# Where the layer norm of the output blocks is done in a four-layer decoder trunk

### Which function is being tuned?

```python
z = x @ w_in + b_in
xr, gr, cb, cc, ch, gc, g_rnn, g_conv = jnp.split(z, SPLITS, axis=-1)
xr_c, c4_new = _causal_dwconv(c4_buf, xr, conv4_w)
xr_c = xr_c + conv4_b
hs, hT = _rglru(xr_c, h0, reset, w_rg_a, b_rg_a, w_rg_x, b_rg_x, rg_lambda)
y_rnn = (hs * jax.nn.silu(gr)) @ w_rnn_out
v, c3_new = _causal_dwconv(c3_buf, cc * ch, conv3_w)
y_conv = (cb * v * jax.nn.silu(gc)) @ w_conv_out
m = jax.nn.sigmoid(g_rnn) * y_rnn + jax.nn.sigmoid(g_conv) * y_conv
out = m @ w_out
x = _layernorm(ALPHA * x + out, ln_g, ln_b)
```

```python
mu = jnp.mean(xf, axis=-1, keepdims=True)
var = jnp.mean(jnp.square(xf - mu), axis=-1, keepdims=True)
y = (xf - mu) * lax.rsqrt(var + LN_EPS)
return (y * g.astype(jnp.float32) + b.astype(jnp.float32)).astype(x.dtype)
```

### Which lines change?

VectorE norms a block itself, in two scalar_tensor_tensor passes: (x - mean) * ln_g, then times rstd, plus ln_b. ScalarE's scaling pass and GpSimd's two passes are gone. In a channel step, norm and cast of the block before stand at the head of VectorE's step, ahead of conv4; the cast stood at its end. ScalarE sums the squares of a block in the step in which its residual is added, behind the eviction of 'cc'; before, it did so in the next step, ahead of 'gr'. GpSimd's statistics move with it, behind the xcb cast and the weight loads. In the last stretch, block i-1 is normed behind the residual of block i; before, block i-2 was finished there. The semaphores a_ln, g_af and d_y give way to d_n.

```diff
@@ -428,13 +426,6 @@
                     e.wait_ge(s_tr[i % 2], 16 * min(i // 2, (17 * (DEPTH - 1) + 1 - i % 2) // 2))
                 e.activation(out=xo[:, i % 2, :], in_=home(i), func=AF.Square,
                              accum_out=stat[:, i % 2, 1:2]).then_inc(a_lq, 1)
-
-            def scale_block(i):
-                if i is None:
-                    return
-                e.wait_ge(g_st, i + 1)
-                e.activation(out=home(i), in_=home(i), func=AF.Identity,
-                             bias=stat[:, i % 2, 7:8], scale=stat[:, i % 2, 6:7]).then_inc(a_ln, 1)
 
             def keep_state(s):
 
@@ -492,7 +483,6 @@
                             e.activation(out=sout[:, c, 22:70].rearrange("p (s k) -> p s k", k=3),
                                          in_=s8(flat(n)[:, 896:1024])[:, :, 5:8], func=AF.Identity,
                                          bias=par(l, 0, c)).then_inc(ev["xr"], 1)
-                    sumsq(normed_at(h, c))
                     if c == 0 and h > 0:
                         e.wait_ge(d_m, 8 * h - 1)
                     if s > 1:
@@ -509,7 +499,7 @@
                         e.wait_ge(full, n + m)
                         e.activation(out=cols(cc, t0, m, N), in_=banks(n, m, N), func=AF.Identity,
                                      bias=par(l, 3, c)).then_inc(ev["cc"], 1)
-                    scale_block(normed_at(h, c))
+                    sumsq(block_at(h, c))
 
                     if c > 0:
                         keep_state(s - 1)
@@ -560,14 +550,11 @@
                                          bias=der_b(l, r, j), scale=0.5).then_inc(ev[kind], 1)
                     if j == 0:
                         keep_state(8 * h + 7)
-                    if j < 2:
-                        sumsq(normed_at(h, 8 + j))
-                        scale_block(normed_at(h, 8 + j))
+                    if j == 1:
+                        sumsq(late_block(h))
             first = 17 * (DEPTH - 1) + 8
             for i in range(first, 17 * DEPTH):
                 sumsq(i)
-                if i > first:
-                    scale_block(i - 1)
 
         def der_b(l, r, j):
 
@@ -613,10 +600,24 @@
                                        op0=ALU.mult, op1=ALU.add,
                                        accum_out=stat[:, i % 2, 0:1]).then_inc(ev["o"], 1)
 
+            def norm(i):
+
+                if i is None:
+                    return
+                v, st = home(i), stat[:, i % 2, :]
+                e.wait_ge(g_st, i + 1)
+                if i % 17 == 0:
+                    e.wait_ge(s_gb, 16 * (i // 17 + 1))
+                after(e.scalar_tensor_tensor(out=v, in0=v, scalar=st[:, 2:3], in1=gb[:, 0, :], op0=ALU.add,
+                                             op1=ALU.mult))
+                ordered()
+                e.scalar_tensor_tensor(out=v, in0=v, scalar=st[:, 6:7], in1=gb[:, 1, :], op0=ALU.mult,
+                                       op1=ALU.add).then_inc(d_n, 1)
+
             def cast_block(i):
                 if i is None or i >= 17 * (DEPTH - 1):
                     return
-                e.wait_ge(g_af, i + 1)
+                e.wait_ge(d_n, i + 1)
                 e.wait_ge(a_lq, i + 1)
                 if i >= 2:
                     e.wait_ge(s_tr[i % 2], 16 * (i // 2))
@@ -655,6 +656,8 @@
                 for c in range(NCH):
                     s = 8 * h + c
                     CW = W if odd else XPAD - 3
+                    norm(normed_at(h, c))
+                    cast_block(normed_at(h, c))
                     e.wait_ge(a_xr, s + 1)
                     e.wait_ge(a_xc, s + 1)
                     e.wait_ge(g_h4, s + 1)
@@ -740,14 +743,14 @@
                         e.tensor_tensor(out=qb[:, c, 0:896], in0=cc[:, 0:896], in1=sgc[:, 0:896], op=ALU.mult)
                         e.tensor_tensor(out=s8(qb[:, c, 896:1024]), in0=s10(cc[:, 898:1058])[:, :, 0:8],
                                         in1=s8(sgc[:, 896:1024]), op=ALU.mult).then_inc(d_q, 1)
-                    cast_block(normed_at(h, c))
                 chain(h, 7)
                 for j in range(NCH):
                     b1, b2 = (xc, sg[:, 0, :]) if j % 2 == 0 else (cc, sgc)
                     if j == 0:
                         residual(h, late_block(h))
-                    if 0 < j < 3:
-                        cast_block(normed_at(h, 7 + j))
+                    if j == 0 or j == 2:
+                        norm(normed_at(h, 8 + j // 2))
+                        cast_block(normed_at(h, 8 + j // 2))
                     if by_tile(h, j):
                         e.wait_ge(ev["g2"], EV[(h, "g2", j, NT[odd] - 1)])
                         e.wait_ge(ev["g1"], EV[(h, "g1", j, NT[odd] - 1)])
@@ -776,13 +779,6 @@
                     e.tensor_tensor(out=mb[:, j, 0:W], in0=b1[:, 0:W], in1=b2[:, 0:W], op=ALU.add).then_inc(d_m, 1)
             first, end = 17 * (DEPTH - 1) + 8, 17 * DEPTH
 
-            def finish(i):
-                e.wait_ge(a_ln, i + 1)
-                v = home(i)
-                after(e.tensor_tensor(out=v, in0=v, in1=gb[:, 0, :], op=ALU.mult))
-                ordered()
-                e.tensor_tensor(out=v, in0=v, in1=gb[:, 1, :], op=ALU.add).then_inc(d_y, 1)
-
             def finish_last(i):
 
                 e.wait_ge(ev["o"], i + 1)
@@ -795,13 +791,12 @@
                 ordered()
                 e.wait_ge(g_st, i + 1)
                 e.scalar_tensor_tensor(out=home(i), in0=xc[:, 0:D], scalar=stat[:, i % 2, 6:7], in1=gb[:, 1, :],
-                                       op0=ALU.mult, op1=ALU.add).then_inc(d_y, 1)
+                                       op0=ALU.mult, op1=ALU.add).then_inc(d_n, 1)
 
             for i in range(first, end):
                 residual(NH, i)
-                if i > first + 1:
-                    finish(i - 2)
-            finish(end - 2)
+                if i > first:
+                    norm(i - 1)
             finish_last(end - 1)
 
         def prog_pool(e):
@@ -859,7 +854,7 @@
                 e.wait_ge(ev["o"], i + 1)
                 e.wait_ge(a_lq, i + 1)
                 if i >= 2:
-                    e.wait_ge(a_ln, i - 1)
+                    e.wait_ge(d_n, i - 1)
                 if i == 0:
                     e.wait_ge(d_par, 2)
                 after(e.tensor_scalar(out=st[:, 2:3], in0=st[:, 0:1], scalar1=-1.0 / D, scalar2=0.0, op0=ALU.mult,
@@ -876,17 +871,6 @@
                 ordered()
                 e.tensor_scalar(out=st[:, 7:8], in0=st[:, 6:7], scalar1=st[:, 2:3], scalar2=0.0,
                                 op0=ALU.mult, op1=ALU.add).then_inc(g_st, 1)
-
-            def affine(i):
-                if i is None:
-                    return
-                v = home(i)
-                e.wait_ge(a_ln, i + 1)
-                if i % 17 == 0:
-                    e.wait_ge(s_gb, 16 * (i // 17 + 1))
-                after(e.tensor_tensor(out=v, in0=v, in1=gb[:, 0, :], op=ALU.mult))
-                ordered()
-                e.tensor_tensor(out=v, in0=v, in1=gb[:, 1, :], op=ALU.add).then_inc(g_af, 1)
 
             def first_state(h, c):
 
@@ -927,7 +911,6 @@
                         e.tensor_copy(out=xr[:, 0:3], in_=hist4[:, c, :]).then_inc(g_h4, 1)
                         e.wait_ge(d_v, s)
                         e.tensor_copy(out=ub[:, 0:2], in_=hist3[:, c, :]).then_inc(g_h3, 1)
-                    stats(normed_at(h, c))
                     e.wait_ge(d_cv, s + 1)
                     if s > 0:
                         e.wait_ge(full, GI[last_gate(s - 1)] + 1)
@@ -938,7 +921,6 @@
                         e.tensor_copy(out=xcb[:, 0:896], in_=xc[:, 0:896])
                         e.tensor_copy(out=s8(xcb[:, 896:1024]),
                                       in_=s11(xc[:, 899:1075])[:, :, 0:8]).then_inc(g_xc, 1)
-                    affine(normed_at(h, c))
                     if s > 0:
                         if c > 0:
                             for which in range(3):
@@ -954,6 +936,7 @@
                         for k in range(4):
                             e.dma_start(out=wo[:, 2 * k:2 * k + 2, :].rearrange("p a n -> p (a n)"),
                                         in_=wout[0, k]).then_inc(s_wo, 16)
+                    stats(block_at(h, c))
                     if not odd:
                         e.wait_ge(ev["ch"], EV[(h, "ch", c, 1)])
                         e.tensor_copy(out=hist3[:, c, :], in_=ub[:, 896:898]).then_inc(g_own, 1)
@@ -963,9 +946,8 @@
                 if not odd:
                     first_state(h, 7)
                 for j in range(NCH):
-                    if j < 2:
-                        stats(normed_at(h, 8 + j))
-                        affine(normed_at(h, 8 + j))
+                    if j == 1:
+                        stats(late_block(h))
                     if j == 0:
                         for which in range(3):
                             load_unit(unit(h, 7, which) + NSLOT)
@@ -1043,7 +1025,7 @@
                 load_late(q)
```

(6 more changed lines are left out.)

### What does the profiler show before the change?

The page is one execution under the profiler, slowest core; times in us unless marked ns, Lnnn a source line. Parts: engine busy times, 40 slices in busy tenths (PEclk is TensorE's granted clock), DMA queues, the critical chain, the costliest instruction groups (busy, mean ns, idle before and its releaser), DMA issues.

```text
span 2706.2 us, 41530 instructions; the slowest of 8 cores (2703.8 to 2706.2 us)
## 1 busy us (share of the span) xinstructions
PE 2662.0 (98%) x14208; PEld 1386.2 (51%) x14208; DVE 1668.0 (62%) x1485; ACT 1363.0 (50%) x1657; POOL 1100.1 (41%) x1239
## 2 busy tenths in 40 slices
PE   7999999999999999999999999999999999999997
PEld 3444455565444455556544445555654444555564
DVE  4773378833788238873388824876348872577626
ACT  4662276721667236761277614676136751476513
POOL 2220056610465306651056621755006651366403
PEclk9999999999999999999999999999999999999999
DMA  8846335582467945567346692565725669154642
GB/s 164 134 70 107 60 69 104 103 145 48 77 111 119 173 76 87 100 116 129 54 86 107 117 182 49 96 117 100 131 39 95 121 118 179 32 108 81 118 100 86
DMA packets 125627, 277.87 MB, mean 103 GB/s; under 512 B 61808, under 2 KB 61808, under 8 KB 124912
## 3 DMA queue, kind: packets, MB, share of 16 engines
q0 software_dynamic: 50112, 182.74, 44.2%
q1 hardware_dynamic: 75312, 92.47, 12.2%
HBM read 407.19 MB, written 37.32 MB: 164 GB/s over the span
## 4 chain that ended last, share of the span: by engine, by line
PE 90%; issue 4%; DVE 3%; ACT 1%; DMA 1%; POOL 0%; DVEq 0%; POOLq 0%; ACTq 0%
PE ps L338 80%; PE ps L364 8%; PE ps L351 1%; DVE ub L691 1%; DVE xc L662 1%; DMA xb_a<-xch 1%; DVE tx L640 0%; ACT xr L464 0%; ACT xc L488 0%; DVE ub L698 0%; DVE xblk L612 0%; POOL xcb L938 0%; DVE sout L695 0%; ACT L539 0%; ACT av L539 0%
## 5 line engine op out<-in xcount | busy, mean ns | idle before, releaser
L338 PE MATMUL ps<-xb_b,wring 128*128 128x384 bf16 x6144 | 1018.9, 326 | 0.0
L338 PE MATMUL ps<-xb_a,wring 128*128 128x512 bf16 x4096 | 908.7, 380 | 26.4 <-DMA wring<-wall 13.6
L338 PEld LDWEIGHTS ps<-xb_b,wring 128*128 128x128 bf16 x6144 | 599.4, 98 | 403.0 <-issue 5.0
L338 PEld LDWEIGHTS ps<-xb_a,wring 128*128 128x128 bf16 x4096 | 398.9, 98 | 518.2 <-issue 48.6
L662 DVE SCALAR_TENSOR_TENSOR xc<-xr,parT,xc 128x1072 f32<-128x1072 bf16 (+1 forms) x192 | 264.2, 1376 | 235.1 <-ACT xc L490 111.7
L827 POOL DMA_DIRECT2D wring<-wall x319 | 181.0, 576 | 537.1 <-PE ps L338 493.5
L338 PE MATMUL ps<-pb,wring 128*128 128x384 bf16 (+1 forms) x1280 | 246.1, 347 | 0.2
L338 PE MATMUL ps<-qb,wring 128*128 128x384 bf16 (+1 forms) x1280 | 246.1, 347 | 0.0
L364 PE MATMUL ps<-wo,mb 128*128 128x512 bf16 x1088 | 244.6, 379 | 0.0
L709 DVE SCALAR_TENSOR_TENSOR cc<-ub,parT,cc 128x1056 f32<-128x1056 bf16 (+1 forms) x128 | 218.1, 1704 | 14.0 <-DVE cc L705 0.9
L865 POOL TENSOR_SCALAR stat<-stat 128x1 f32<-128x1 f32 x68 | 19.0, 279 | 507.5 <-ACT xo L429 507.5
(11 more groups left out here) (132 smaller groups left out, 3065.9 us busy)
## 6 DMA issues: line engine op xcount, KB each, us to landing
wring<-wall POOLq DMA_DIRECT2D x319, 512.0 KB, 11.3
xres<-xblk SPq DMA_DIRECT2D x51, 512.0 KB, 3.6
xblk<-xres SPq DMA_DIRECT2D x47, 512.0 KB, 8.6
xblk<-xtok SPq DMA_DIRECT2D x17, 512.0 KB, 8.7
wo<-wout POOLq DMA_DIRECT2D x16, 512.0 KB, 22.5
y<-xblk SPq DMA_DIRECT2D x13, 512.0 KB, 3.5
gbt<-gb SPq DMA_DIRECT2D x4, 1024.0 KB, 39.3
xb_b<-xch POOLq DMA_DIRECT2D x3, 768.0 KB, 22.6
```

The costliest lines, as they stand in the source:

```text
L338: ins = e.matmul(ps[:, n % 8, 0:N], wring[:, un % NSLOT, half, k, :], src[:, t, k, :] if src is xb[h % 2] else src[:, k, t * N:(t + 1) * N ...
```

### How fast was the old version?

| | before |
|---|---|
| median of 3 runs | 2708.82 us |
| the profiled execution | 2707.74 us |
| its span on the slowest core | 2706.2 us |
| TensorE (PE) busy | 2662.0 us, 98% |
| VectorE (DVE) busy | 1668.0 us, 62% |
| ScalarE (ACT) busy | 1363.0 us, 50% |
| GpSimd (POOL) busy | 1100.1 us, 41% |
| chain that ended last, share on PE | 90% |

### Faster or slower?

The kernel after takes 2701.73 us, the median of 12 runs, against 2708.82 us before, the median of 3.

A forecast was written before the change was run, and what follows sets the result against it. TensorE, busy 98% of the span, was taken as the bound. 2708.8 - 8 (channel steps) + 7 (last stretch) gave 2707.8 us, put at 2706 us for small unlisted stalls, range 2695 to 2717 us.

The forecast's parts named there:

- -8 us in the channel steps: In the channel steps, earlier 'ch' evictions and hidden VectorE passes win back 8 us of TensorE's 11.1 us of short waits.
- +7 us in the last stretch: In the last stretch, VectorE waits for statistics: near 4.45 us a block against 3.61, about +7 us over eight gaps.
- small stalls that no row listed: Ahead of the end, earlier evictions may hide small unlisted stalls, lowering the forecast from 2707.8 to 2706 us.
- the short waits in TensorE's list: Inside the channel steps, 'ch' evictions hold TensorE 8.3 us and the xcb cast 2.8 us; 8 us expected back, perhaps all.
- GpSimd's two affine passes: In even halves, their removal ends the overlap making VectorE's pb product take 3.38 us; 'ch' evictions come about 2 us earlier.
- 2.6 us of new VectorE work: Ahead of conv4, two new VectorE passes of 1.28 us each are hidden, as VectorE idles 2.28 us in an even step.
- The way to slower: In channel steps, late statistics cost 0.5 us in 59 steps, about 2737 us; slower by over 2% had chance 0.03.

### Why the time fell by 7 us and not by 3

The prediction had the direction right and the net too small: 2706 us with 2695 to 2717 us, against 2701.73 us. It summed -8 us in the channel steps, +7 us in the last stretch, and 1.8 us for small stalls that no row listed. Measured were -12.4 us and +5.5 us.

**What bounds the kernel.** It took TensorE as the limit, and the short waits in TensorE's list, 11.1 us, as all that could be won in the channel steps; it expected 8 us of them. This step failed, in two ways. Of the 11.1 us only 5.4 us stand in steps with an output block; the other 5.7 us lie in the first half, which has none, and are the same after. And the list is not the ceiling. In the three even halves with blocks TensorE ran at the pace of a loop through VectorE and ScalarE: conv4, scan, pb product (the scan's output times silu(gr)), ScalarE's tanh and the passes behind it, the next step's evictions, conv4 again. It is 13.41 us from conv4 to the tanh and 12.24 us from there to the next conv4, 25.65 us, while TensorE's own work in a step is 25.04 us. The gain there is the difference of the two periods over 21 steps, 13.3 us, less about 0.9 us lost elsewhere: 12.4 us net, more than the whole list, in which only 5.4 us vanished. Matmul records overlap (a gate matmul starts 0.16 us ahead of the recorded end of the group before it), so a list of idle time understates such a delay. The 1.8 us for stalls not listed pointed the right way but was worked out from nothing; 13.3 - 5.4 = 7.9 us stood in no row.

**What frees the steps.** It named GpSimd's two affine passes (times ln_g, plus ln_b) beside the pb product. They do stretch it: it takes 3.38 us beside them and 1.26 us without. But keeping them off pb by one wait, in the kernel before, gave only 4.7 us by the trace and steps of 25.34 us: the xcb cast (the bf16 copy of conv4's output, which the gate matmuls read), held up behind the statistics on GpSimd, was the next limit. Moving only the squares and statistics into the step of the residual, with ScalarE's scaling and GpSimd's passes left in place, gave 12.9 us by the medians, 2695.37 against 2708.24 us, of which the trace shows 11.8 us in the steps ahead of the last stretch. That is the main cause of the outcome: the statistics leave the stretch between conv4 and the xcb cast, the cast ends 6.7 us and not 9.9 us behind the start of conv4, and the scan is no longer stretched by it (2.29 against 2.83 us). The part that the change's name puts first, the norm on VectorE, isn't needed for it: where both are done, the second relief finds the step at TensorE's own pace already. Without that norm the last stretch also stays at its old length, so the move alone is the faster kernel: VectorE's last pass ends at 2690.80 us with it and at 2696.73 us after the whole change. Putting the statistics alone behind the cast in the same step cost 6.2 us, since ScalarE's scaling then waits for them ahead of the tanh; putting the squares alone behind 'gr' cost 7.2 us. So neither of these reorderings within the step pays; what pays is the step in which the statistics are worked out. How the gain of that move divides between the earlier cast and the shorter scan was not isolated; by the loops as added up both are needed, as the first is 24.92 us with the shorter scan and would be 25.46 us without its 0.54 us, and the one over the cast was 25.34 us.

**The room for the norm.** That 2.6 us of new VectorE work fit ahead of conv4 was right. VectorE is busy 60.4 us longer in all, and it still idles 0.81 us ahead of conv4 in an even step.

**The last stretch.** The mechanism was right, the term a little too large: forecast 4.45 us a block and +7 us, measured 4.48 us and +5.5 us. The forecast applied the slower pace to all eight gaps. The first is still set by TensorE (3.45 us), the second is 4.23 us, so the eight take 34.57 us against 28.58 us, and the part behind the start of the last residual is 0.44 us shorter. Norming two blocks behind instead of one, and nothing else, made the last stretch 45.00 us long instead of 47.47 us (2698.09 against 2701.73 us by the medians): VectorE had waited for statistics only one residual old.

**The way to slower.** The fear was that statistics behind the xcb cast come too late. They are ready at 1419.73 us, 8 us ahead of the norm that needs them at 1427.99 us, because their squares come a step earlier too. The move that was feared is the one that paid.

### What carries over to other kernels?

Before taking the list of waits of the busiest engine as the ceiling of a gain, compare the period of a repeated step with that engine's own work in it; where the period is longer, follow the loop through the other engines and add up its links. There may be two loops close together (25.65 and 25.34 us here), and relieving the first then pays only down to the second. Work that nobody needs at once, here six one-column instructions, should not stand in a queue ahead of a cast that the next matmuls need: move it a step away, with what feeds it.

### What did the runs show of the hardware?

An instruction of GpSimd can hold up one of VectorE until it ends. Before the change GpSimd's first affine pass ran from 1421.92 to 1424.26 us, VectorE's pb product started at 1421.96 us and took 3.38 us: 2.30 us to the end of that pass and 1.08 us more, near the 1.26 us that it takes after the change. With the squares and statistics moved a step earlier and the affine passes kept, it took 3.12 us: 2.04 us to the end of the pass beside it and again 1.08 us. The Trainium skill, "SBUF — State Buffer", section "Who interferes with whom", says that a VectorE instruction with two inputs in SBUF contends with a GpSimd instruction that reads SBUF, and that the port pair they share is an exclusive lock; both pairs of rows agree.

Tiny instructions of GpSimd are stretched too, which was not expected: its six one-column statistics instructions took 5.35 us beside VectorE's conv4 passes and 2.92 us when ScalarE's squares came behind 'gr' and they started 0.5 us before those passes ended. A start later by 2.4 us (from 1.27 to 3.71 us behind the start of conv4) therefore cost nothing at their end. VectorE lost nothing there: its conv4 passes took 4.21 us in both runs.
